# A tile's last eight second-table rows come in the next tile's first steps; the first segment's level blocks are added on VectorE

**Profiler page.** One profiled execution on the slowest core, in us unless ns is written; L12 is line 12 of the kernel. 1 busy time (PEld: TensorE's weight loads), 2 busy tenths in 40 slices (PEclk: granted clock), 3 DMA queues, 4 the chain that ended last, 5 costly groups with the idle time before them and its releaser, 6 DMA issues.

```text
span 3901.7 us, 49152 instructions
## 1 busy us (share of the span) xinstructions
PE 2809.8 (72%) x18591; PEld 1498.6 (38%) x18591; DVE 2504.4 (64%) x5849; ACT 659.5 (17%) x1879; POOL 2366.7 (61%) x2194
## 2 busy tenths in 40 slices
PE   7887347887947787869468887866556666576577
PEld 5667335554603444446024444543122222331111
DVE  3435989776795676768947767769655565683411
ACT  3341112331101222201012222100011111000000
POOL 0000356777457777774667767765667777677775
PEclk9998777899978998879789998888787877798899
DMA  3214678999889999999899999998999999999998
GB/s 129 69 42 177 246 281 303 352 398 395 314 307 388 374 397 384 387 405 349 318 355 395 403 381 344 395 383 295 335 406 403 407 395 409 398 397 383 409 401 333
DMA packets 372966, 1330.61 MB, mean 341 GB/s; under 512 B 40349, under 2 KB 75577, under 8 KB 361593
## 3 DMA queue, kind: packets, MB, share of 16 engines
q0 software_dynamic: 314576, 1145.45, 76.0%
q1 hardware_dynamic: 58152, 182.02, 12.3%
HBM read 1315.76 MB, written 11.29 MB: 340 GB/s over the span
## 4 chain that ended last, share of the span: by engine, by line
POOL 23%; DMA 16%; PE 13%; DVE 10%; issue 8%; ACT 1%; DVEq 0%; ACTq 0%
POOL ring_v L757 11%; POOL ring_u L757 11%; DMA ring_v<-in_peer_v,idx_t 10%; PE pacc L1114 6%; DMA ring_u<-in_peer_u,idx 5%; DVE ring_u L1461 2%; PE pm L1089 2%; PE pm L1075 1%; PE pm L1306 1%; DMA ring_u<-in_peer_v,idx_t 1%; PE pm L1094 1%; PE pm L1320 1%; DVE arena L1717 1%; DVE arena L1718 1%; DVE arena L1720 1%
## 5 line engine op out<-in xcount | busy, mean ns | idle before, releaser
L757 POOL DMA_INDIRECT ring_u<-in_peer_u,idx x1088 | 1203.0, 1106 | 963.9 <-DVE gates L1706 400.3
L1461 DVE CUSTOM_DVE_ANT_0 ring_u<-ring_u,h 128x1024 f32<-128x1024 f32 x1088 | 1300.2, 1225 | 610.3 <-DMA ring_u<-in_peer_u,idx 581.9
L1114 PE MATMUL pacc<-ring_v,spread_w 128*32 128x512 f32 x4128 | 1111.7, 695 | 519.9 <-DMA ring_v<-in_peer_v,idx_t 513.4
L757 POOL DMA_INDIRECT ring_v<-in_peer_v,idx_t x1032 | 1103.2, 1069 | 526.5 <-issue 280.1
L1114 PEld LDWEIGHTS pacc<-ring_v,spread_w 128*32 128x32 f32 x4128 | 180.7, 117 | 1213.5 <-DMA ring_v<-in_peer_v,idx_t 1002.9
L1075 PE MATMUL pm<-hT,wts 128*128 128x256 f32 (+2 forms) x2656 | 515.9, 351 | 11.0 <-DMA wts<-in_sets 6.3
L1075 PEld LDWEIGHTS pm<-hT,wts 128*128 128x128 f32 x2656 | 440.2, 197 | 118.7 <-issue 59.6
L1089 PE MATMUL pm<-arena 64*64 64x64 f32 (+1 forms) x6256 | 329.8, 242 | 92.1 <-DVE arena L1544 36.6
L1089 PEld LDWEIGHTS pm<-arena 64*64 64x64 f32 x6256 | 263.9, 144 | 226.1 <-issue 83.0
L1075 PE MATMUL pm<-wts,hT 128*128 128x384 f32 (+1 forms) x576 | 198.3, 499 | 7.1 <-DMA wts<-in_sets 7.1
L1075 PE MATMUL pm<-wts,mixT 128*128 128x128 f32 (+1 forms) x1152 | 146.8, 282 | 11.1 <-DVEq L543 5.1
(11 more groups left out here) (233 smaller groups left out, 2740.2 us busy)
## 6 DMA issues: line engine op xcount, KB each, us to landing
wts<-in_sets SPq DMA_DIRECT2D x82, 1536.0 KB, 9.2
ring_u<-in_peer_u,idx POOLq DMA_INDIRECT x1088, 7.9
ring_v<-in_peer_v,idx_t POOLq DMA_INDIRECT x1032
wts<-in_sets SPq DMA_DIRECT2D x11, 1024.0 KB, 17.1
arena<-in_subkeys SPq DMA_DIRECT2D x5, 1024.0 KB, 12.4
arena<-in_x_prompt SPq DMA_DIRECT2D x8, 512.0 KB, 10.9
out<-arena SPq DMA_DIRECT2D x64, 64.0 KB
out<-h POOLq DMA_DIRECT2D x8, 512.0 KB, 8.2
```

Of the source, the lines that this page charges most:

```text
L757: pool.indirect_dma_start(out=out, out_offset=None, in_=table, in_offset=bass.IndirectOffsetOnAxis(ap=index.bitcast(U32), axis=0)).then_in ...
L1114: x = pe.matmul(pacc[out, c, :], spread_w[:, blocks % 2, quad, place % EIGHTH, :], row[:, c * 512:(c + 1) * 512], start=(place == 0), stop ...
L1461: v.tensor_tensor_reduce(ring_u[:, row, :], ring_u[:, row, :], h1[:, g % 4, :], 1.0, 0.0, ALU.mult, ALU.add, dots[:, slot:slot + 1]).then_ ...
```

**Starting point.**

| | before |
|---|---|
| time, median of 3 | 3923.65 us (3920.86 to 3925.14) |
| the profiled execution | 3903.83 us, span 3901.7 us |
| TensorE matmul busy | 2809.8 us (72%) |
| VectorE busy | 2504.4 us (64%) |
| POOL busy (issue of the gathers) | 2366.7 us (61%) |
| ScalarE busy | 659.5 us (17%) |
| moved by DMA | 1330.61 MB, mean 341 GB/s |
| gathers, first table / second table | 1088 / 1032 |

**Reference program.**

```python
P = LayerNorm(x) @ w_in
m = concat(RWKV7(P[:, :1792]), DiffAttn(P[:, 1792:])) @ w_out
h = LayerNorm_1(ALPHA * h + m)
# PEER, for each token: 8 heads x top 16 of 16,384 keys -> idx (128 per token), gate
u = u_tab[idx]                      # first table, rows of 1,024 floats
act = gelu(sum(u * h, -1))          # 128 dots per token
f = sum((gate * act) * v_tab[idx])  # second table, rows of 1,024 floats
h = LayerNorm_2(ALPHA * h + f)
```

**Modification.** The round's steps are cut anew. `close` becomes `weigh` (GELU and weights of tile g) and `sum` (addition and norm of a tile). In rounds 1 to 6 the last two pieces (eight rows) of tile g-1's second-table rows are left over; in round g+1 they come beside its first two mixing steps, then `sum` of tile g-1, then `open`. POOL's wait for the round's indices is a step of its own, `list`. In the first segment the `levels` steps no longer multiply the old block by the identity: the matmuls start a fresh sum, and VectorE adds it to the old block in place of ScalarE's copy.

```diff
-def spread(g, mixes):
-
-    left_u = [(q, part) for q in range(u_pieces(g)) for part in range(2)] if g < len(TILES) else []
-    left_v = [(q, c) for q in range(v_pieces(g - 1)) for c in range(2)] if g > 0 else []
-    n_u, n_v = len(left_u), len(left_v)
-    order = [("open", g, None)]
-    all_u, all_v = sum(x[1] for x in mixes), sum(x[2] for x in mixes)
-    sum_u = sum_v = 0.0
-    for name, free_u, free_v in mixes:
-        order.append(("mix", None, name))
-        sum_u, sum_v = sum_u + free_u / all_u, sum_v + free_v / all_v
-        while True:
-            due_u = bool(left_u) and n_u - len(left_u) < round(sum_u * n_u)
-            due_v = bool(left_v) and n_v - len(left_v) < round(sum_v * n_v)
-            if due_u:
-                order.append(("u", g, left_u.pop(0)))
-            if due_v:
-                order.append(("v", g - 1, left_v.pop(0)))
-            if not due_u and not due_v:
-                break
-    assert not left_u and not left_v
-    return order + [("close", g, None)]
+def u_steps(g):
+    return [(q, part) for q in range(u_pieces(g)) for part in range(2)]
+
+
+def v_steps(g):
+    return [(q, c) for q in range(v_pieces(g)) for c in range(2)] if g >= 0 else []
+
+
+HEAD = 2
+BEHIND = 2 * HALVES
+
+
+def spread(g, mixes, over):
+
+
+    rows_v = v_steps(g - 1)
+    before, now = (v_steps(g - 2)[-BEHIND:], rows_v[:len(rows_v) - BEHIND]) if over else (v_steps(g - 2)[-BEHIND:], rows_v)
+    order = [("list", g, None)] + ([] if before else [("open", g, None)])
+    parts = [(mixes[:HEAD], g - 2, before), (mixes[HEAD:], g - 1, now)] if before else [(mixes, g - 1, now)]
+    left_u, all_u, sum_u = u_steps(g), sum(x[1] for x in mixes), 0.0
+    n_u = len(left_u)
+    for some, tile, left_v in parts:
+        n_v, all_v, sum_v = len(left_v), sum(x[2] for x in some), 0.0
+        for name, free_u, free_v in some:
+            order.append(("mix", None, name))
+            sum_u, sum_v = sum_u + free_u / all_u, sum_v + free_v / all_v
+            while True:
+                due_u = bool(left_u) and n_u - len(left_u) < round(sum_u * n_u)
+                due_v = bool(left_v) and n_v - len(left_v) < round(sum_v * n_v)
+                if due_u:
+                    order.append(("u", g, left_u.pop(0)))
+                if due_v:
+                    order.append(("v", tile, left_v.pop(0)))
+                if not due_u and not due_v:
+                    break
+        assert not left_v
+        if tile == g - 2:
+            order += [("sum", tile, None), ("open", g, None)]
+    assert not left_u
+    return order + [("weigh", g, None)] + ([] if over or g == 0 else [("sum", g - 1, None)])
...
-            order += spread(g, mixes[at:end])
+            order += spread(g, mixes[at:end], 0 < g < SEGMENTS[-1].first_tile - 1)
...
-                elif kind == "close":
-                    if g < len(TILES):
-                        act.wait_ge(S["u_used"], u_before(g + 1) * PIECE)
-                        act.activation(dots[:, 0:u_slots(g)], dots[:, 0:u_slots(g)], ACT.Gelu).then_inc(S["gelu_done"], 1)
-                    if g > 0:
-                        rows = TILES[g - 1][0].rows
-                        tl.next(S["mv2s"])
-                        act.activation(sd2[0:rows, :], mv2[0:rows, 1:2], ACT.Sqrt, bias=eps_ln[0:rows, :]).then_inc(S["sd2s"], 1)
+                elif kind == "weigh":
+                    act.wait_ge(S["u_used"], u_before(g + 1) * PIECE)
+                    act.activation(dots[:, 0:u_slots(g)], dots[:, 0:u_slots(g)], ACT.Gelu).then_inc(S["gelu_done"], 1)
+                elif kind == "sum":
+                    rows = TILES[g][0].rows
+                    tl.next(S["mv2s"])
+                    act.activation(sd2[0:rows, :], mv2[0:rows, 1:2], ACT.Sqrt, bias=eps_ln[0:rows, :]).then_inc(S["sd2s"], 1)
 
             def turned(s, t):
 
...
                                            ACT.Copy).then_inc(S["z_read"], 1)
                             if l < 5:
                                 tl.next(S["xm_full"])
-                                act.activation(xm[:, 0:s.chunks, :], pm[:, 2, 0:s.width].rearrange("p (c n) -> p c n", n=CH),
-                                               ACT.Copy).then_inc(S["x_ready"], 1)
+                                if s.n > 0:
+                                    act.activation(xm[:, 0:s.chunks, :], pm[:, 2, 0:s.width].rearrange("p (c n) -> p c n", n=CH),
+                                                   ACT.Copy).then_inc(S["x_ready"], 1)
                             tl.next(S["xz_full"])
-                            act.activation(xt[:, 0:s.chunks, :], pm[:, 0, 0:s.width].rearrange("p (c n) -> p c n", n=CH),
-                                           ACT.Copy).then_inc(S["xt_ready"], 1)
+                            if s.n > 0:
+                                act.activation(xt[:, 0:s.chunks, :], pm[:, 0, 0:s.width].rearrange("p (c n) -> p c n", n=CH),
+                                               ACT.Copy).then_inc(S["xt_ready"], 1)
                             yield "level"
                     elif kind == "chunks":
                         w = s.width
...
                             for c in range(s.chunks):
                                 x = per_head(1, c * CH, CH, joins[:, l - 1, c, :], xm[:, c, :])
                             x.then_inc(S["z_full"], 1)
-                            if l < 5:
+                            alone = s.n == 0
+                            if l < 5 and not alone:
                                 keep_block(2, w, xm)
                             tl.next(S["xt_ready" if l > 1 else "bon_read"])
-                            keep_block(0, w, xt)
+                            if not alone:
+                                keep_block(0, w, xt)
                             tl.next(S["z_read"])
                             if l < 5:
                                 for c in range(s.chunks):
-                                    x = per_head(2, c * CH, CH, xt[:, c, :], zs[:, c, :], False, True)
+                                    x = per_head(2, c * CH, CH, xt[:, c, :], zs[:, c, :], alone, True)
                                 x.then_inc(S["xm_full"], 1)
                             for c in range(s.chunks):
-                                x = per_head(0, c * CH, CH, zs[:, c, :], xt[:, c, :], False, True)
+                                x = per_head(0, c * CH, CH, zs[:, c, :], xt[:, c, :], alone, True)
                             x.then_inc(S["xz_full"], 1)
                             yield "level"
                     elif kind == "chunks":
...
                 pass
 
             def extra(kind, g):
-                if kind == "open" and g < len(TILES):
+                if kind == "list":
                     if folds(g) > 1:
                         v.wait_ge(S["h1_twin"], 16)
                         v.wait_ge(S["folded"], 1)
-                elif kind == "close":
+                elif kind == "weigh":
+                    seg, t = TILES[g]
+                    n = u_slots(g)
+                    tl.next(S["gelu_done"])
                     if g > 0:
-                        r = slice(0, TILES[g - 1][0].rows)
-                        x = h1[r, (g - 1) % 4, :]
-                        v.wait_ge(S["v_summed"], pieces_before(g) * PIECE)
-                        tl.told(v.scalar_tensor_tensor(x, x, ALPHA, pacc[r, :, :].rearrange("p a n -> p (a n)"), ALU.mult, ALU.add), S["f_read"])
-                    if g < len(TILES):
-                        seg, t = TILES[g]
-                        n = u_slots(g)
-                        tl.next(S["gelu_done"])
-                        if g > 0:
-                            v.wait_ge(S["weight_turned"], g)
-                        v.tensor_tensor(wgt[:, 0:n], dots[:, 0:n], gates[:, seg.n % 2, t, 0:n], ALU.mult).then_inc(S["weight_ready"], 1)
-                        v.wait_ge(S["weight_ready"], g + 1)
-                    if g > 0:
-                        layer_norm(x, st2, mv2, sd2, TILES[g - 1][0].rows, ln2, S["mv2s"], S["sd2s"], S["y_ready"])
+                        v.wait_ge(S["weight_turned"], g)
+                    v.tensor_tensor(wgt[:, 0:n], dots[:, 0:n], gates[:, seg.n % 2, t, 0:n], ALU.mult).then_inc(S["weight_ready"], 1)
+                    v.wait_ge(S["weight_ready"], g + 1)
+                elif kind == "sum":
+                    r = slice(0, TILES[g][0].rows)
+                    x = h1[r, g % 4, :]
+                    v.wait_ge(S["v_summed"], pieces_before(g + 1) * PIECE)
+                    tl.told(v.scalar_tensor_tensor(x, x, ALPHA, pacc[r, :, :].rearrange("p a n -> p (a n)"), ALU.mult, ALU.add), S["f_read"])
+                    layer_norm(x, st2, mv2, sd2, TILES[g][0].rows, ln2, S["mv2s"], S["sd2s"], S["y_ready"])
 
             def mixing(steps):
                 for kind, s, j in steps:
...
                         tl.told(v.tensor_tensor(bonus[:, 0:w], pm[:, 0, SEG:SEG + w], V, ALU.mult), S["bon_read"])
                     elif kind == "levels":
```

(12 more changed lines are left out.)

**Effect.** Change in run time: +1.5%.

The changed kernel takes 3977.97 us (median of 9, 3967.14 to 3993.15), the kernel before beside it 3922.26 us (10 executions, 3907.23 to 3931.14): ratio 1.0148, 95% interval 1.013 to 1.0166. It is 56 us slower where 35 us faster was forecast.

A forecast was written before the change was run, and what follows sets the result against it. DMA queues were taken to bound the kernel while tables are gathered, with TensorE busy 82 of 100 us before; 3923.65 - 14 (first segment) - 21 (tile boundaries) gave about 3889 us, range 3864 to 3917.

The forecast's parts named there:

- the price of the removed products: First segment's levels: nine identity products fewer per head pair save 17 us, less 3 for VectorE's addition: -14 us.
- the gain at the tile boundaries: Six round boundaries: eight-row rings bridge sum and norm, 5 us back at three segment boundaries, 2 at three inner: -21 us.
- My strongest counter-case: Six boundaries: TensorE waits longer for VectorE's addition before turning weights, 6 us more each, without gain 3960 us; slower 0.09.

**Why the prediction was wrong.**

**The measured outcome, 56 us slower, has two causes of about equal size.** The kernel before with the new levels of the first segment alone took 29 us more (3951.52 us, ratio 1.0074), with the new rounds alone 32 us more (3954.89 us, 1.008). The levels are the five doublings that build an inverse in the first segment, before any table row is gathered; in a round, one tile's first-table rows and the tile before's second-table rows are gathered and summed.

**First step that failed: the price of the removed products.** I took two identity products to stick out of ScalarE's copy of z (a level's intermediate product) by 1.0 us a level, and forecast 17 us of gain less 3 us for the addition on VectorE, 14 us. The records last 408 ns, but records that follow each other overlap: four of them stand in the trace of the kernel before as one stretch of 1.13 us and not of 1.63.

```profile
66.70 1.13 PE L1094 MATMUL pm<-arena,block_in 128*128 128x256 f32 x4
```

With VectorE's additions kept, the products lengthened the five levels of a head pair by 0.94 us only (16.00 to 16.94 us at the full clock), 0.2 us a level. VectorE's place in the chain took more than that: with TensorE's clock at 1.00 the five levels took 15.59 us with the products and ScalarE's copy, and 16.00 us with neither. A gain of nothing where 14 us were forecast.

**What turned it into a loss: one engine now takes two chains in one order, and TensorE's clock falls.** VectorE used to be free during the levels, and had the attention's probabilities ready 2.6 us before TensorE came to them. Now it comes to them after its last addition, and TensorE stands 1.5 us at the end of the levels, while inside the levels it is 0.56 busy instead of 0.89. Then the granted clock falls to its lower level (1.2 GHz) for most of the chunk steps behind. Their instructions are unchanged, but they take 21.9 to 22.4 us at a mean of 0.50 to 0.55 where they took 17.5 us at 0.84. Four such stretches lose 18.7 us, the levels of the two pairs that begin at half clock another 8.7: together nearly all of the 29 us. With the levels alone POOL's first gather came at 430 instead of 403 us, and the delay stayed between 24 and 31 us over the next 1,100 gathers. The Trainium skill ("TensorE: Matmul & The Clock Gate", Part 1: The HAM clock gate) says that the throttled clock is the default and activity releases it. The trace agrees in part: the clock fell behind levels in which TensorE was 0.56 busy, but also behind some in which it was 0.90 busy.

**How the loss divides between the clock and the longer chain.** Not all of the 18.7 us is the clock. Where the clock fell to 0.55 to 0.57 behind the old levels, which happened in five of the 24 head pairs of the six kernels that have them, the chunk steps took 19.6 to 20.1 us, 2.1 to 2.6 more than at 0.84. The change lost 4.7 us in each. From this I estimate some 10 us of clock and 9 us of chain in the four chunk stretches. In the levels the chain costs 0.4 us a pair (16.00 against 15.59 us at the full clock), 1.6 us in all, and the clock the other 8 us of the two slow pairs. Together that is an estimated 18 us of clock and 10 us of chain. The experiments with unread products agree in direction but do not measure it: issued at their old places they brought 12 of the 29 us back, only 3 of them before the first gather; put only in the 1.5 us standstill, they brought three of four chunk stretches to 0.71 or 0.72, which took 19.8 to 20.0 us, and left the kernel 21 us behind; with one more a level TensorE was 0.90 busy in the levels, the chunk steps still ran at 0.55, and 26 us stayed. So a busy TensorE inside the levels isn't enough. Which stretch of TensorE's work decides whether the clock falls stays open.

**Second step that failed: the gain at the tile boundaries.** I expected the eight-row rings to bridge them, 5 us back at each segment's end and 2 at each inner one, 21 us. A part of that came: at the end of the first segment's rounds the queues no longer stand still for 10 us, and around the ends of the second and third segment's rounds the mean DMA share over 140 us rose from 0.93 to 0.96 and from 0.94 to 0.99, worth 4 and 7 us; around the first it went from 0.88 to 0.87, with a new dip where POOL waits 7.6 us for VectorE's dots. But the eight rows are not gained, they are postponed. Leaving them out did not shorten the first round (433.1 against 435.1 us, at 361 against 369 GB/s). A round that leaves nothing over itself takes them up: with rows left over only where a segment ends, the turn of the weights (the transpose on TensorE that opens the next tile's sum) was 15 to 18 us late and then 6, -2 and 2 us after the next round, and the kernel took as long as before (1.0007, 0.9989 to 1.0025). Left over at inner boundaries alone, it was even a little faster (0.9968, 0.9947 to 0.9988). Left over at all six, a lag of 25 to 30 us is there after the first rounds and is never worked off. Four rows instead of eight halved the loss (15 us), five boundaries instead of six left 25 us.

**My strongest counter-case was right in sign and wrong in mechanism.** It laid the loss on TensorE's wait for VectorE's addition before it turns the weights, 31.3 us in the kernel before, and gave it 6 us more at each boundary. That wait is there, 10.3 us once and 1.3 to 1.4 us at the other boundaries, but in sum it fell to 25.6 us (weight loads, 7 times):

```profile
  PEld pacc L1146: 25.6, 7
```

VectorE's own wait for the postponed rows (8 us at inner boundaries) is there too, but the kernel with the inner boundaries alone has it and is not slower.

**What stays open.** Why two neighbouring boundaries with rows left over cost what each alone does not, the runs don't show. What they do show is where a good part of the time lies: the gathers' packets, the same in number and bytes, took 2,990 us with the new rounds alone and 2,997 in the changed kernel, against 2,965 before and 2,975 to 2,977 with rows left over at every other boundary. Behind the first gather the profile with the new rounds alone is 39 us longer than that of the kernel before, and 25 us of these are packets that take longer, not queues that stand empty. Why they take longer no run shows. The new rounds alone also reached their first gather 9 us later than the kernel before, with the same first segment, so the rounds themselves may have cost less than 32 us. The kernels with fewer boundaries also have the sum directly behind the weighting in the other rounds, so they are not the kernel before there.

**What to carry to other kernels.**

Price a small product by the distance between record starts in the stretch, not by its own duration: the page before had it, 360 records with a mean of 406 ns in 102.8 us of busy time, 286 ns each. And ask what the engine that takes over was doing meanwhile: work given to an engine that walks several chains in one order delays the other chains. Where a stretch at the full clock carries the path, look at what TensorE does in and behind it, since untouched code after it may pay. Rows put off past a boundary come back in the next round; here that cost nothing at every other boundary (3924.58 us, and 3912.14 at the inner ones, against 3924.57) and 32 us at all six. So try a postponement at alternate boundaries before putting it at every one.

**What the runs showed of the hardware that I had not expected.**

The same instructions get different clocks. Six kernels have the first segment of the kernel before, and reached their first gather at 403, 403, 410, 411, 411 and 412 us. In the kernel with the new rounds alone (412 us) the first pair's chunk steps ran at a granted 0.57 (19.63 us), the other three at 0.73 to 0.85 (17.5 to 17.9 us), where the kernel before (403 us) had 0.84 or 0.85 in all four. So one profile of such a stretch is uncertain by some 9 us, a third of the loss that was looked for in it. The same page of the Trainium skill and section says that the gate's measure runs free of the program; this difference would fit, though no run shows the cause.

And more work for TensorE went with a faster kernel: with the unread products, which compute nothing, the kernel with the new levels took 3939.1 us and not 3951.5, with intervals of the two ratios that overlap (1.0032 to 1.0068 and 1.0047 to 1.01).
